# Lengths of q and k, decay sums and state loads placed among the last projection blocks of a hybrid layer

### What is the reference?

```python
def _l2norm(x):
    return x * lax.rsqrt(jnp.sum(x * x, -1, keepdims=True) + 1e-6)
...
def _gated_delta_chunked(q, k, v, g, beta, S0):
...
    G = jnp.cumsum(gc, axis=-1)
...
    decay = jnp.where(incl, jnp.exp(jnp.where(incl, diff, 0.0)), 0.0)
    kk = jnp.einsum('nbhid,nbhjd->nbhij', kc, kc)
    lower = jnp.where(strict, bc[..., :, None] * kk * decay, 0.0) + jnp.eye(C, dtype=jnp.float32)
...
    qk = jnp.einsum('nbhid,nbhjd->nbhij', qc, kc) * decay
...
def _rwkv7_scan(r, decay, k, v, kk, a, S0):
    def step(S, xs):
        r_t, d_t, k_t, v_t, kk_t, a_t = xs
        sa = jnp.einsum('bhvk,bhk->bhv', S, -kk_t)
        S = (S * d_t[:, :, None, :] + sa[..., None] * (kk_t * a_t)[:, :, None, :]
             + v_t[..., None] * k_t[:, :, None, :])
        return S, jnp.einsum('bhvk,bhk->bhv', S, r_t)
...
def _gdn_branch(proj, conv_buf, S0, p):
    B, L, _ = proj.shape
    qkv, conv_new = _causal_conv(proj[..., :OFF_ALPHA], conv_buf.astype(jnp.float32),
                                 p['conv_w'].astype(jnp.float32))
    qkv = jax.nn.silu(qkv)
    q = _l2norm(qkv[..., :QK_A].reshape(B, L, H_A, DK_A))
    k = _l2norm(qkv[..., QK_A:2 * QK_A].reshape(B, L, H_A, DK_A))
    v = qkv[..., 2 * QK_A:].reshape(B, L, H_A, DV_A)
    g = -jnp.exp(p['a_log'].astype(jnp.float32)) * jax.nn.softplus(proj[..., OFF_ALPHA:OFF_BETA] + p['dt_bias'])
    beta = jax.nn.sigmoid(proj[..., OFF_BETA:OFF_Z])
    o, S = _gated_delta_chunked(q, k, v, g, beta, S0.astype(jnp.float32))
...
def _layer(x, c, conv_buf, gdn_S, shift_buf, rwkv_S, p):
...
    h = x * (1.0 + sc1) + sh1
    proj = (h @ p['w_in']).astype(jnp.float32)
    ya, conv_new, gdn_new = _gdn_branch(proj, conv_buf, gdn_S, p)
    yb, shift_new, rwkv_new = _rwkv7_branch(proj, shift_buf, rwkv_S, p)
    mg = jax.nn.sigmoid(proj[..., OFF_MERGE:])
    merged = (mg[..., :D] * (ya.astype(x.dtype) @ p['p_a'])
              + mg[..., D:] * (yb.astype(x.dtype) @ p['p_b']))
```

### What was edited?

The squares of q and k are worked out by ScalarE, block after block, in place of one VectorE instruction. The sums of the squares follow the second v block instead of the third, and the spreading of the lengths stands between the third and the fourth v block. VectorE applies the lengths before it convolves the third v block, and works out the decays before the first. The first decay sums and the turning of the old RWKV states follow the last v block; the turning uses banks 4, 5, 2 and 3. The turning of the last rows of each sequence stands behind the products of k with k and q. The filling with zeros and the loads of the old states wait for an earlier projection block.

```diff
@@ -302,6 +302,7 @@
         def kind_of(t):
             return int(t == 2)
 
+        Z_BANK = [4, 5, 2, 3]
         UPD_BANK, ZST_BANK = [1, 4, 6, 7], [1, 5, 6, 7]
         ROW32 = [slice(32 * j, 32 * j + 32) for j in range(4)]
 
@@ -443,7 +444,7 @@
             fill(Zb[:, :], 0.0)
             n_const[0] = st.n["pool_chain"]
 
-            pool.wait_ge(S("proj_mm"), NP_MG)
+            pool.wait_ge(S("proj_mm"), NP_QKV + 4)
             pool.wait_ge(S("ab_mm"), 1)
             st.do(pool.memset(flat(ring, 4096, 8192), 0.0), "seq_prep")
 
@@ -568,13 +569,13 @@
                 ring_load(n)
 
 
-            sp_.wait_ge(S("proj_mm"), NP_MG)
-            load(Ss, state_gdn[0].rearrange("s h k v -> k s h v"), "gdn_in")
             sp_.wait_ge(S("seq_prep"), PREP_ZRAW)
             for h in range(2):
                 for s in range(NSEQ):
                     load(Zraw[64 * h:64 * h + 64, s, :, 64 * h:64 * h + 64],
                          state_rwkv[0, s, h:HB:2].rearrange("b v k -> v b k"), "rwkv_in")
+            sp_.wait_ge(S("proj_mm"), NP_QKV + 8)
+            load(Ss, state_gdn[0].rearrange("s h k v -> k s h v"), "gdn_in")
...
@@ -827,22 +828,32 @@
             act.wait_ge(S("kb"), 1)
             f(sq[:, 0:4, :], cum, ACT.Exp, scale=-1.0, name="e_factor")
             f(cum, cum, ACT.Exp, "e_factor")
-            for j in range(QB):
+            def squared(j):
+
+                if j == 4:
+                    act.wait_ge(S("bonus_mm"), 1)
+                f(sq[:, j, :], qkv[:, j, 0:T], ACT.Square, "qk_sq", hold=False)
+
+            for j in range(QB - 2):
                 projected(NP_QKV + j)
-                if j >= 2:
-                    conv_silu(j - 2)
+                for i in ((j - 2, j - 1) if j == 8 else (j - 1,) if j == 9 else (j - 2,)):
+                    if i >= 0:
+                        conv_silu(i)
+                        if i < 8:
+                            act.wait_ge(S("conv_silu"), i + 1)
+                            squared(i)
             lengths(2)
-            conv_silu(QB - 2)
+            for j in range(QB - 2, QB):
+                projected(NP_QKV + j)
+                conv_silu(j - 1)
             conv_silu(QB - 1)
 
-            for w in range(4):
-                act.wait_ge(S("last_t"), w + 1)
-                f(last_out[0:[108, 108, 108, 126][w], tok(w)], bank[w][0:[108, 108, 108, 126][w], 0:P],
-                  ACT.Copy, "last_ev", hold=False)
-
-            for i in range(8):
+            def z_turn_ev(i):
                 act.wait_ge(S("z_turned"), i + 1)
-                f(flat(ring, 512, 4096 + 512 * i), bank[4 + i % 4][:, :], ACT.Copy, "z_ev", hold=False)
+                f(flat(ring, 512, 4096 + 512 * i), bank[Z_BANK[i % 4]][:, :], ACT.Copy, "z_ev", hold=False)
+
+            for i in range(4):
+                z_turn_ev(i)
 
             for q, t in enumerate(ORDER):
 
@@ -850,6 +861,13 @@
                 f(eg[:, :], gc[:, :], ACT.Exp, "decay_exp", hold=False)
                 act.wait_ge(S("dt"), q + 1)
                 f(DT, DT, ACT.Exp, "decay_exp", hold=False)
+                if q == 0:
+                    for i in range(4, 8):
+                        z_turn_ev(i)
+                    for w in range(4):
+                        act.wait_ge(S("last_t"), w + 1)
+                        f(last_out[0:[108, 108, 108, 126][w], tok(w)], bank[w][0:[108, 108, 108, 126][w], 0:P],
+                          ACT.Copy, "last_ev", hold=False)
                 if q == 1:
                     act.wait_ge(S("gdn_in"), 32)
                 mg(q, "g")
@@ -1124,12 +1142,26 @@
             dve.wait_ge(S("e_factor"), 3)
             tt(r_, r_, cum, ALU.mult, "F_ready")
 
+            def log_decays(t):
+                cp(gb.rearrange("p (h i) -> p h i", h=4), over(g_log[:, t, :], P), "gb")
+
             for b in range(QB):
-                if b == 9:
+                if b == 8:
                     dve.wait_ge(S("bonus_mm"), 1)
                     cp(bonus[:, :, :], bank[0][:, 0:24].rearrange("p (t h) -> p t h", t=3), "bonus_ev")
-                    dve.wait_ge(S("conv_silu"), 8)
-                    tt(sq, qkv[:, 0:8, 0:T], qkv[:, 0:8, 0:T], ALU.mult, "sq")
+                    dve.wait_ge(S("sp_ln"), 1)
+                    ts(sp_tmp[:, 0], sp_tmp[:, 0], 0.0, None, ALU.max)
+                    tt(sp_tmp[:, 0], sp_tmp[:, 0], sp_tmp[:, 2], ALU.add)
+                    tt(g_log[:, :, :], sp_tmp[:, 0], a_neg[:, :].unsqueeze(1).broadcast_to([P, 3, HA]), ALU.mult)
+                    ts(g_log[:, :, :], g_log[:, :, :], -1.0, None, ALU.mult)
+                    log_decays(2)
+                if b == 10:
+                    dve.wait_ge(S("len_ev"), 2)
+                    st.do(V.reciprocal(len_rows, len_rows), "len_inv")
+                    for i in range(8):
+                        dve.wait_ge(S("len_all"), PAIRS + i + 1)
+                        stt(qkv[:, i, 0:T], qkv[:, i, 0:T], P ** -0.5 if i < 4 else 1.0, bank[i % 4][:, 0:T],
+                            ALU.mult, ALU.mult, "len_used")
                 dve.wait_ge(S("proj_ev"), NP_QKV + b + 1)
...
@@ -1148,18 +1180,6 @@
                         stt(seqs(acc[:, SEQ:T]), srow[:, :, w:w + LS], c, seqs(acc[:, SEQ:T]), ALU.mult, ALU.add,
                             "conv_sum" if w == 3 else None)
 
-            dve.wait_ge(S("len_ev"), 2)
-            st.do(V.reciprocal(len_rows, len_rows), "len_inv")
-            for b in range(8):
-                dve.wait_ge(S("len_all"), PAIRS + b + 1)
-                stt(qkv[:, b, 0:T], qkv[:, b, 0:T], P ** -0.5 if b < 4 else 1.0, bank[b % 4][:, 0:T],
-                    ALU.mult, ALU.mult, "len_used")
-            dve.wait_ge(S("sp_ln"), 1)
-            ts(sp_tmp[:, 0], sp_tmp[:, 0], 0.0, None, ALU.max)
-            tt(sp_tmp[:, 0], sp_tmp[:, 0], sp_tmp[:, 2], ALU.add)
-            tt(g_log[:, :, :], sp_tmp[:, 0], a_neg[:, :].unsqueeze(1).broadcast_to([P, 3, HA]), ALU.mult)
-            ts(g_log[:, :, :], g_log[:, :, :], -1.0, None, ALU.mult)
-
             def add_update(r):
                 dve.wait_ge(S("seq_prep"), PREP_S + 2 * r + 2)
                 dve.wait_ge(S("seq_upd"), r + 1)
@@ -1171,7 +1191,8 @@
             for q, t in enumerate(ORDER):
                 kind = int(t == 2)
 
-                cp(gb.rearrange("p (h i) -> p h i", h=4), over(g_log[:, t, :], P), "gb")
+                if q:
+                    log_decays(t)
                 dve.wait_ge(S("g_mm"), q + 1)
                 cp(gc[:, 0:4], bank[7][:, 0:4])
                 tt(gc[:, 4:8], bank[7][:, 4:8], gc[:, 0:4], ALU.subtract)
@@ -1191,6 +1212,8 @@
                 a4 = aT[:, :].rearrange("p (h i) -> p h i", h=4)
                 tt(a4, a4, masks[:, kind, 1, :].unsqueeze(1).broadcast_to([P, 4, P]), ALU.mult, "gdn_mat")
 
+                if q == 0:
+                    dve.wait_ge(S("conv_silu"), QB)
                 for h in range(HB):
                     dve.wait_ge(S("rw_mm"), HB * q + h + 1)
                     tt(MT[:, h, :].rearrange("p (a i) -> p a i", a=2),
@@ -1655,14 +1678,14 @@
                               start=True, stop=True)
             sig(last, "bonus_mm")
             project_ring(6, range(4))
-            project_ring(7, range(3))
-
-            pe.wait_ge(S("sq"), 2)
+            project_ring(7, range(2))
+
+            pe.wait_ge(S("qk_sq"), 8)
             pe.wait_ge(S("gate_ev"), 3)
             for b in range(8):
                 last = mm(bank[1][0:8, 0:T], col_sel[:, 7 - b:15 - b], sq[:, b, :], start=(b == 0), stop=(b == 7))
             sig(last, "len_mm")
-            project_ring(7, [3])
+            project_ring(7, [2])
             pe.wait_ge(S("len_inv"), 2)
             pe.wait_ge(S("bonus_ev"), 1)
             for b in range(8):
@@ -1670,28 +1693,44 @@
                     pe.wait_ge(S("len_used"), PAIRS + b - 3)
                 sig(mm(bank[b % 4][:, 0:T], ident[0:8, b:b + 1].broadcast_to([8, P]), len_rows,
                        start=True, stop=True), "len_all")
-
+            project_ring(7, [3])
+
+            def decay_sums(q, t):
+
+                kind = int(t == 2)
+                pe.wait_ge(S("gb"), q + 1)
+                for h in range(4):
+                    mm(bank[6][:, tok(h)], gb[:, tok(h)], masks[:, kind, 1, :], start=True, stop=True)
+                mm(bank[7][:, 0:4], masks[:, kind, 1, :], g_log[:, t, :], start=True, stop=True)
+                mm(bank[7][:, 4:8], (same_seq if kind else ones)[:, :], g_log[:, t, :], start=True, stop=True)
+                for h in range(4):
+                    last = mm(bank[7][:, 8 + 8 * h:16 + 8 * h], gb[:, tok(h)],
+                              seq_rows[:, :] if kind else ones[:, 0:8], start=True, stop=True)
+                sig(last, "g_mm")
+
+            pe.wait_ge(S("proj_ev"), NP_MG - 1)
+            decay_sums(0, 2)
+            pe.wait_ge(S("proj_ev"), NP_MG)
             pe.wait_ge(S("len_used"), PAIRS + 8)
-            pe.wait_ge(S("last_q"), QB)
-            for w in range(4):
```

(41 more changed lines are left out.)

### Where does the old version spend its time?

The page is one execution under the profiler, slowest core; times in us unless marked ns, Lnnn a source line. Parts: engine busy times, 40 slices in busy tenths (PEclk is TensorE's granted clock), DMA queues, the critical chain, the costliest instruction groups (busy, mean ns, idle before and its releaser), DMA issues. The chain is left out here.

```text
span 1444.4 us, 18560 instructions
## 1 busy us (share of the span) xinstructions
PE 1247.6 (86%) x7612; PEld 713.0 (49%) x7612; DVE 484.5 (34%) x1135; ACT 231.1 (16%) x451; POOL 132.7 (9%) x179
## 2 busy tenths in 40 slices
PE   3699999968889979978969899998888988898866
PEld 1455546547768659654446454443333443444322
DVE  0333266745445326332264122221111111211018
ACT  2021334130211110110002111111111111111000
POOL 6000000020400000000000111111111111111000
PEclk8799889967799989999979999999999999999988
DMA  9544711040250110043334688999999999999763
GB/s 307 185 175 175 279 42 58 1 93 4 59 147 3 46 48 26 1 164 133 117 124 182 258 311 343 419 424 421 412 408 415 395 399 420 391 393 392 269 268 138
DMA packets 94675, 319.31 MB, mean 221 GB/s; under 512 B 21270, under 2 KB 36202, under 8 KB 68860
## 3 DMA queue, kind: packets, MB, share of 16 engines
q1 hardware_dynamic: 80104, 290.10, 51.6%
q0 software_dynamic: 11520, 25.19, 4.5%
q10 hardware_dynamic: 2964, 2.80, 0.6%
HBM read 306.90 MB, written 27.92 MB: 232 GB/s over the span
## 5 line engine op out<-in xcount | busy, mean ns | idle before, releaser
L2136 PE MATMUL bank<-ring,MT 128*64 128x512 f32 (+1 forms) x608 | 206.0, 654 | 48.2 <-issue 48.2
L2136 PEld LDWEIGHTS bank<-ring,MT 128*64 128x64 f32 (+1 forms) x608 | 71.1, 162 | 162.7 <-issue 162.7
L1582 PE MATMUL bank<-hx,ring 128*128 128x384 f32 x416 | 145.5, 513 | 6.5 <-DVE hx L996 5.5
L1461 DVE SCALAR_TENSOR_TENSOR gate<-zs,slot_gate,bank 128x256 f32<-128x256 f32 x40 | 19.2, 480 | 325.0 <-ACT zs L966 325.0
L1582 PEld LDWEIGHTS bank<-hx,ring 128*128 128x128 f32 x416 | 83.4, 202 | 66.1 <-issue 9.7
L2136 PE MATMUL bank<-qr,MT 128*64 128x512 f32 (+1 forms) x208 | 103.6, 657 | 2.7 <-issue 2.7
L2121 PE MATMUL bank<-inv,qr 128*64 128x512 f32 (+1 forms) x304 | 94.9, 597 | 0.0
L2136 PE MATMUL bank<-hx,MT 128*128 128x512 f32 (+1 forms) x208 | 91.7, 594 | 0.0
L1705 PE MATMUL bank<-hx,ring 128*128 128x384 f32 x256 | 88.9, 506 | 0.0
L498 POOL DMA_INDIRECT MT<-h_rows,slot_ids x40 | 40.8, 1020 | 470.1 <-PE bank L2046 450.3
L2121 PE MATMUL bank<-qr 128*64 128x512 f32 (+1 forms) x208 | 73.0, 596 | 0.6 <-ACT qr L970 0.6
(11 more groups left out here) (408 smaller groups left out, 1722.5 us busy)
## 6 DMA issues: line engine op xcount, KB each, us to landing
ring<-in_we_gate_dram SPq DMA_DIRECT2D x38, 1024.0 KB, 13.2
ring<-in_we_up_dram SPq DMA_DIRECT2D x38, 1024.0 KB, 24.1
inv<-in_we_down_dram SPq DMA_DIRECT2D x38, 1024.0 KB, 22.7
qr<-in_we_down_dram SPq DMA_DIRECT2D x26, 1024.0 KB, 23.7
ring<-in_w_ada_dram SPq DMA_DIRECT2D x12, 2048.0 KB, 14.2
ring<-in_w_in_dram SPq DMA_DIRECT2D x7, 2048.0 KB, 9.1
qr<-in_we_gate_dram SPq DMA_DIRECT2D x13, 1024.0 KB, 15.4
qr<-in_we_up_dram SPq DMA_DIRECT2D x13, 1024.0 KB, 26.6
```

The source lines that it names most:

```text
L1461: V.scalar_tensor_tensor(out=act_t[:, j % 2, :], in0=sil[:, j % 2, :], scalar=slot_gate[:, j % 6:j % 6 + 1], in1=gu_bank(j)[:, DE:2 * DE], ...
L1582: last = mm(bank[4 + n % 4][:, 0:T], ring[:, u, k, tok(c)], hT[:, k, :], start=(k == 0), stop=(k == KC - 1))
L2136: last = mm(two(gu_bank(j)[rows, :]), hgT[:, j % 2, k, rows], gu_w[slot][:, :, k, :], start=(k == 0), stop=(k == KC - 1))
```

### What were the times without the change?

| | before |
|---|---|
| median of 3 runs | 1448.04 us (1446.37 to 1448.91) |
| the profiled execution: its own time | 1446.43 us |
| the profiled execution: span of the profile | 1444.4 us |
| granted clock of TensorE, mean of the span | 0.907 |
| busy share PE, DVE, ACT, POOL | 86%, 34%, 16%, 9% |
| busy share of PE from 292 to 303 us | 0.19 of 11.00 us |

### What did the forecast say?

Bound: a chain with one engine working at a time, 38.0 us from the last v block to VectorE's k-q start. Moving that start from 329.7 to about 308 saves 21.7, plus 1.5: 1448.0 - 23.2 = about 1425 us, range 1419 to 1432.

### Faster or slower?

The kernel now needs 1.6% less time.

The changed kernel took 1425.16 us, the median of four runs (1422.51 to 1427.50), beside 1448.47 us before (four runs, 1446.37 to 1449.52): a ratio of 0.984, 95% interval 0.9816 to 0.9864. The profiled execution took 1422.51 us with a span of 1420.8 us, 23.6 us less than the 1444.4 us of before.

A forecast was written before the change was run, and what follows sets the result against it.

The forecast's parts named there:

- The spreading, moved onto a TensorE that had worked without a break: Ahead of the last v block: sixteen spreading matmuls at full clock, about 5.3 us instead of 10.60.
- The fill beside the last block goes: Beside the last v block: GpSimd's fill, which held a small copy to 4.40 us, is taken out.
- The last v block ends 5.5 us later: With the spreading ahead of it, the last v block ends near 291.7 + 5.5 = 297.2 us.
- The convolution, no longer held up: Behind the last block: eviction and convolution about 4.5 us (301.7), exponentials near 307, k-q products near 308.
- 1.5 us more from the products behind it at a higher clock: Behind VectorE's k-q start: an estimated further 1.5 us saved by products at a higher clock.
- Everything behind moves along by the full amount: Later expert loads wait on this chain's results, so they move along by the full amount, 23.2 us.
- Squares on ScalarE and the turning of the last rows fall into idle time: ScalarE's squares and the turning of the last rows: nothing taken off the gain for them.
- The rival of a lower clock in a later stretch: From 400 to 520 us: clock 0.94 to 0.74 costs 28 us, about 1453 us; slower given 0.03.
- two terms: The last v block ending 5.5 us later, and 1.5 us saved by the products behind at a higher clock.

The follow-up runs named there:

- second series of runs: The changed kernel again with no edit, against the kernel before: 1426.25 us beside 1445.28 us, ratio 0.9863 (0.9844 to 0.9881).

### Why was the prediction right, and where it missed?

The main cause of the 23.3 us: before, the engines worked one after the other behind the last v block, and from ScalarE's copying it out to VectorE's start on the products of k with k and q (k-q products) 38.03 us passed; after, 10.22 us. The change pays for it with 7.25 us ahead of that point, since the spreading of the lengths now stands before the last block (23.02 us instead of 15.77 from one v block's copying out to the last one's). The sum is 20.6 us, and 18.9 us in the profile of a second series of runs. It needs both halves. With the fill and the loads of the old states put back behind the last block, the kernel took 1443.16 us where the kernel before took 1445.47 us: TensorE stood 16.09 us until the states had landed. With the reciprocal, the spreading and the use of the lengths put back behind the convolution, it took 1441.35 us. The early loads alone, on the kernel before, gave 1440.00 us, 5.5 us less; 4.2 of them lie in this stage, where one pair of VectorE copies took 0.38 us instead of 4.40. So the gain is no sum of shares: each half uncovers the wait that the other removes. One part was not put back by itself, so its share is not shown: the decay sums, which stood between the turning and VectorE's use of them before (321.16 to 323.56 us) and stand beside the convolution of the last block after (297.52 to 299.81).

- *The spreading, moved onto a TensorE that had worked without a break, takes half of its 10.60 us.* It took 5.42 us at a granted clock of 0.98 (6.20 us in a second profile). Right. In the variant that left it behind the convolution it took 10.60 us at 0.50 again.
- *The fill beside the last block goes, and the old states are there when TensorE turns them.* The prediction gave the early loads no price but the freed copy, 4.0 us by the trace. That was too little: with the lengths early and the loads late, the landing of the states set VectorE's start 15.5 to 17.2 us later.
- *The last v block ends 5.5 us later.* Mis-sized: 7.25 us. The term left out that the clock could give way under the last block itself; that block took 7.12 us instead of 5.43, in a stretch with a clock of 0.77 on average, though TensorE was busy all 7.00 us of it.
- *The convolution, no longer held up, ends 4.5 us after the last block, ScalarE's exponentials near 307 us, the k-q products near 308.* The SiLU behind the convolution starts at 302.22, the exponentials end at 306.76, TensorE's k-q products at 307.19, and VectorE starts at 307.94. What held VectorE for the last 0.75 us was not on the list: a product of 128 by 4 took it 1.06 us from 306.85 instead of 0.17, beside a GpSimd product (2.34 us from 305.54). The times were met because this profile was 1.2 us ahead already at the second v block (274.70 against 275.92), which hid most of the slower last block. That lead is chance: behind the 24 thin products of the bonus (2.74 us, 128 by 2), ScalarE's copies out of the block before and the block behind were 7.84 us apart in this profile and 9.53 to 9.54 us in the seven others, the second profile of the same kernel among them; the granted clock of the block behind was 1.00 here and 0.76 in the kernel before.
- *1.5 us more from the products behind it at a higher clock.* Wrong. The RWKV products ran at a granted clock of 0.56 from 312 to 319 us, their first groups of four took 0.66 us where they had taken 0.64. In place of a gain came a loss: VectorE's second k-q product took 2.02 us instead of 0.69, beside a GpSimd product (2.18 us from 307.96) that had overlapped with other work before. From VectorE's k-q start to the first step of the inverses it is 10.94 us after and 9.64 us before, 1.3 us longer; all of it lies ahead of the first RWKV product (4.34 us instead of 2.92). The GpSimd products wait for the turning, which now comes earlier beside VectorE's work; no run moved them, so that they cause both delays is read from the rows.
- *Everything behind moves along by the full amount.* Nearly so: the third tile's k-q start went from 534.27 to 513.52 us, and GpSimd's first and fourth gather of expert rows moved by 20.5 us (795.49 to 774.98) and then by 23.2 us (823.08 to 799.89). The last 2.7 us arose in the passes over the first experts, and the runs do not tie them to the change: the two gathers are 27.59 us apart in this profile of the kernel before and 24.91 in that of the changed kernel, but 24.93 in the kernel before with nothing but the loads moved, and 27.34 in the changed kernel with the lengths late.
- *Squares on ScalarE and the turning of the last rows fall into idle time.* Right for the squares: with eight of them on ScalarE, 0.52 us each, TensorE went from the second v block into the sums without a wait; with them back on VectorE TensorE waited 3.15 us and the kernel took 1430.76 us beside 1426.25 us. The turning of the last rows was not put back by itself; in the trace TensorE does it from 308.85 to 309.46 us and then still waits 2.82 us for VectorE.
- *The rival of a lower clock in a later stretch* did not come about: 105.30 us of TensorE at 0.94 in that stretch, as against 105.31 at 0.94 before.

So the main mechanism, a serial chain taken apart, was right, and the closeness to 1425 us was in part luck: two terms were too good by 1.75 and 2.8 us, and between the two profiles 1.2 us ahead of the stage and 2.7 us in the expert passes, which nothing ties to the change, filled the gap. In the second series of runs the gain was 19.0 us by the medians (1445.28 to 1426.25), nearer to the 18.9 us of its stage.

### What carries over to other kernels?

Where the engines take turns, look for each wait that would end last if the one in front of it went: a transfer that lands shortly before it is needed (here issued until 308.08 us and used at 315.02) can become the new wait as soon as the work ahead of it is moved, and then has to be moved with it. A small matrix product was cheaper here between two large ones (5.42 us) than behind the last of them, after a wait (10.60 us); but the large one behind it paid part of it (7.12 us instead of 5.43). Before moving a GpSimd instruction, look at which VectorE instruction it will then run beside.

### What did the runs show of the hardware?

- The pair of small VectorE copies that took 4.40 us in the kernel before began at 292.35 us, beside a GpSimd fill (291.77, 3.51 us), and ended at 296.75, just after the next fill (295.34, 1.38 us) had ended at 296.72; the pair took 0.38 us where no fill ran. The Trainium skill, page "SBUF — State Buffer", section "Who interferes with whom", says that VectorE and GpSimd share one pair of ports, that a copy can need this pair, and that whoever comes second waits for the whole instruction. The trace agrees.
- In the changed kernel VectorE's product of two tiles in SBUF took 2.02 us from 308.67 instead of 0.69, and ended 0.55 us after a GpSimd product (307.96, 2.18 us), while the product before it, with one input in a bank, kept its 0.69 us. The same section of the Trainium skill says that a VectorE instruction with two inputs in SBUF contends with a GpSimd instruction that reads SBUF, and that one with at most one such input does not, unless it runs in a mode that uses both pairs of ports. The two products agree with it.
- The granted clock can fall while TensorE shows no gap: in the changed kernel TensorE was busy 6.00 of 6.00 us at 0.98 with the products of 8 rows, then 7.00 of 7.00 us at 0.77 with a full block. In all four profiles with the spreading ahead of the last block, that block took 7.12 to 8.23 us; in the kernel before, where the sums of the squares (5.33 us, 8 columns of weights) stand ahead of it, 5.43 us. What the clock reacts to was not tried.
